# Sixteen experts sorted by token count and packed into twelve passes of column groups, their weights in one ring of nine matrices

## What was changed

Experts are ranked by their token counts on VectorE. The four with the fewest tokens get room for 64 rows, the next eight for 96, the last four for 128: 48 parts of 32 rows, four parts to a pass, so 12 passes of 128 rows. A pass that holds several experts multiplies column groups of 32, 64 or (where the four parts are not in equal halves) several groups of 32 rows, each by its own expert's matrix, into its own rows of the result. The weights go through one ring of nine matrices in the order of the passes, and each slot is free after the last pass that reads it; the expert's number is read from the ranking. Rows beyond an expert's room go to 64 further blocks that run only if some expert has too many. The ranks come one product earlier, the loops over passes are unrolled, and the diagonal gates are built near the end of the passes.

```diff
-BIG_BLOCKS = (TOK + P - 1) // P
-N_BLOCK = N_EXP * BIG_BLOCKS
+PARTS = [2] * 4 + [3] * 8 + [4] * 4
+OWNER = [r for r in range(N_EXP) for _ in range(PARTS[r])]
+N_PASS = len(OWNER) // 4
+N_MORE = N_EXP * ((TOK - 32 * PARTS[0] + P - 1) // P)
+N_BLOCK = N_PASS + N_MORE
+WRING = 9
...
-        t += [("ple_gate", i), ("ple_proj", i)]
+        t += [("ple_gate", i)]
         if i == TILE_ORDER[1]:
             t += [("rank", 0)]
+        t += [("ple_proj", i)]
...
+def pass_owners(p):
+    return OWNER[4 * p:4 * p + 4]
+
+
+def weight_order():
+
+
+    order, seen = [], set()
+    for p in range(N_PASS):
+        new = [r for r in dict.fromkeys(pass_owners(p)) if r not in seen]
+        seen.update(new)
+        order += [(r, j) for j in range(3) for r in new]
+    return order
+
+
+WEIGHTS = weight_order()
+WEIGHT_AT = {w: n for n, w in enumerate(WEIGHTS)}
+LAST_PASS = {r: p for p in range(N_PASS) for r in pass_owners(p)}
...
+        ring_w = [view(4096 * i, 4096) for i in range(WRING)]
+        silu = view(36864, D_EXP)
+        h_tok = view(37376, D_EXP)
+        xg = [view(38016 + 1024 * i, D) for i in range(2)]
+        xgT = [view(42112 + 1024 * i, KC, P) for i in range(2)]
+        y_exp = [view(44160 + 1024 * i, D) for i in range(2)]
...
-            sp.wait_ge(later_filled, lat["mix", TILE_ORDER[-1]] + 1)
-            for j in range(3):
-                load_expert_weights(0, 0, j)
-            sp.wait_ge(later_filled, len(later))
-            sp.wait_ge(dve_later, l_dve)
-            sp.wait_ge(indices_ready, 1)
-            for j in range(3):
-                load_expert_weights(0, 1, j)
-
-            load_expert_weights(1, 0, 0)
-            load_expert_weights(1, 0, 1)
-            load_expert_weights(1, 1, 0)
-            load_expert_weights(1, 1, 1)
-            load_expert_weights(1, 0, 2)
-            with sp.Fori(2, N_EXP // 2) as q:
-                load_expert_weights(q, 0, 0)
-                load_expert_weights(q, 0, 1)
-                load_expert_weights(q - 1, 1, 2)
-                load_expert_weights(q, 1, 0)
-                load_expert_weights(q, 1, 1)
-                load_expert_weights(q, 0, 2)
-            load_expert_weights(N_EXP // 2 - 1, 1, 2)
+            sp.wait_ge(seated, 1)
+            for n, (r, j) in enumerate(WEIGHTS):
+                if n == 0:
+                    sp.wait_ge(later_filled, lat["mix", TILE_ORDER[-1]] + 1)
+                if n == 5:
+                    sp.wait_ge(later_filled, len(later))
+                    sp.wait_ge(act_later, l_act)
+                    sp.wait_ge(dve_later, l_dve)
+                    sp.wait_ge(indices_ready, 1)
+                if n >= WRING:
+                    was, j_was = WEIGHTS[n - WRING]
+                    sp.wait_ge((gated_done, up_done, down_done)[j_was], LAST_PASS[was] + 1)
+                expert = sp.value_load(seats[0:1, r:r + 1], min_val=0, max_val=N_EXP - 1)
+                src = A[names[j]][0][bass.ds(expert, 1)].rearrange("o (k p) c -> p (o k) c", p=P)
+                sp.dma_start(ring_w[n % WRING].rearrange("p (k c) -> p k c", k=src.shape[1]), src).then_inc(ew_in[n % WRING], 16)
...
-            def up_product(s, j):
-                w = ew[s][j].rearrange("p (k c) -> p k c", k=KC)
+            def shares(p):
+                owners_p = pass_owners(p)
+                if len(set(owners_p)) == 1:
+                    return [(owners_p[0], slice(0, P))]
+                if owners_p[0] == owners_p[1] and owners_p[2] == owners_p[3]:
+                    return [(owners_p[2 * x], slice(64 * x, 64 * x + 64)) for x in range(2)]
+                return [(r, slice(32 * x, 32 * x + 32)) for x, r in enumerate(owners_p)]
+
+            def weights_ready(p, j):
+                for r in dict.fromkeys(pass_owners(p)):
+                    n = WEIGHT_AT[r, j]
+                    pe.wait_ge(ew_in[n % WRING], 16 * (n // WRING + 1))
+
+            def matrix(r, j):
+                return ring_w[WEIGHT_AT[r, j] % WRING].rearrange("p (k c) -> p k c", k=4 if j == 2 else KC)
+
+            def up_product(p, j):
                 for k in range(KC):
-                    mm = nc.tensor.matmul(ps[:, 2 + j, :], xgT[s][:, k, :], w[:, k, :], start=(k == 0), stop=(k == KC - 1))
+                    for r, rows in shares(p):
+                        mm = nc.tensor.matmul(ps[rows, 2 + j, :], xgT[p % 2][:, k, rows], matrix(r, j)[:, k, :],
+                                              start=(k == 0), stop=(k == KC - 1))
                 return mm
 
-            def turn_h():
-                for k in range(4):
-                    mm = nc.tensor.transpose(ps[:, 4, k * P:(k + 1) * P], h_tok[:, k * P:(k + 1) * P], ident)
...
+            def down_product(p):
+                for h in range(2):
+                    for k in range(4):
+                        for r, rows in shares(p):
+                            mm = nc.tensor.matmul(ps[rows, 5 + h, :], hT[:, k, rows],
+                                                  matrix(r, 2)[:, k, 512 * h:512 * h + 512], start=(k == 0), stop=(k == 3))
...
+            turn_x(xg[0]).then_inc(x_turned, 1)
+            for p in range(N_PASS):
+                weights_ready(p, 0)
+                pe.wait_ge(act_x, p + 1)
+                pe.wait_ge(dve_x, p + 1)
+                if p:
+                    pe.wait_ge(silu_done, p)
+                up_product(p, 0).then_inc(gated_done, 1)
+                if p:
+                    turn_hidden(p - 1)
+                weights_ready(p, 1)
+                up_product(p, 1).then_inc(up_done, 1)
+                if p + 1 < N_PASS:
+                    pe.wait_ge(xg_in[(p + 1) % 2], 16 * ((p + 1) // 2 + 1))
+                    turn_x(xg[(p + 1) % 2]).then_inc(x_turned, 1)
+                if p:
+                    finish_pass(p - 1)
+            turn_hidden(N_PASS - 1)
+            finish_pass(N_PASS - 1)
...
+            with pe.If(most > 0):
...
+                link(v.tensor_copy(e_count, bank(n, 1)[:, 0:16]))
+                link(v.scalar_tensor_tensor(out=e_key, in0=e_count, scalar=float(N_EXP), in1=expert, op0=ALU.mult, op1=ALU.add))
+                link(v.tensor_tensor(ahead, mine(e_key), other(e_key), ALU.is_gt))
+                link(v.tensor_reduce(e_place, ahead, AX_X, ALU.add))
+                link(v.tensor_tensor(ahead, other(e_place), mine(expert), ALU.is_equal))
+                link(v.tensor_tensor(ahead, ahead, other(expert), ALU.mult))
+                link(v.tensor_reduce(e_seat, ahead, AX_X, ALU.add))
+                v.tensor_copy(seats, e_seat).then_inc(seated, 1)
...
+                link(v.tensor_scalar(e_room, e_place, 4.0, None, ALU.is_ge))
+                link(v.scalar_tensor_tensor(out=e_room, in0=e_place, scalar=12.0, in1=e_room, op0=ALU.is_ge, op1=ALU.add))
+                link(v.tensor_scalar(e_room, e_room, 32.0, 64.0, ALU.mult, ALU.add))
...
+                link(v.tensor_tensor(over_by, rank, spread(e_room), ALU.subtract))
+                link(v.tensor_tensor(row, rank, spread(e_base), ALU.add))
...
             for j in range(2):
                 for i in range(NT):
                     last = v.tensor_scalar(gate_diag[:, j, i, :], ident, gates2[:, j, i:i + 1], None, ALU.mult)
             last.then_inc(diag_ready, 1)
-            expert_step(0, 0)
-            expert_step(0, 1)
-            with dve.Fori(1, N_EXP // 2 - 1) as q:
-                expert_step(q, 0)
-                expert_step(q, 1)
-            expert_step(N_EXP // 2 - 1, 0)
-            expert_step(N_EXP // 2 - 1, 1, last=True)
-            turned_hidden(N_EXP // 2 - 1, 1)
-            finish_expert(N_EXP // 2 - 1, 1)
+            turned_hidden(N_PASS - 1)
+            finish_pass(N_PASS - 1)
...
+            by_block = list_d.bitcast(U32).rearrange("(b p) o -> p (b o)", p=P)
...
```

More of the change, by code:

```diff
@@ L444, in bass_hybrid_decoder_step_kernel @@
         ln = view(38016, 4, D)
[L445 to L452, removed]
-        def routing(k):
[L456 to L467, removed]
+        ple_w = view(20480, KC, D)
+        ple_p = view(28672, 2, D)
+        p_tok = view(30720, NT, 256)
+        pT = view(32000, 2, TOK)
+        router_parts = view(33152, TOK)
+        ple_sig = [view(33728 + 1024 * i, D) for i in range(2)]
+        group_score = view(37744, NT, 4)
+        group_hot = view(37764, NT, 4)
+        pair_sums = view(37784, NT, 4, 6)
+        ahead = view(35776, N_EXP, N_EXP)
+        e_count, e_key, e_place, e_four, e_twelve, e_room, e_base, e_shift = (view(36032 + 16 * i, N_EXP) for i in range(8))
+        e_seat, e_top = view(36160, N_EXP), view(36176, 1)
+        def routing(k):
+            return view(36864 + 80 * k, NT, 16)
+        ring_w = [view(4096 * i, 4096) for i in range(WRING)]
[4 more added lines that the diff above has]
+        y_exp = [view(44160 + 1024 * i, D) for i in range(2)]
+        hT = view(46208, 4, P)
         picked = [[view(12288 + 2048 * i + 1024 * j, D) for j in range(2)] for i in range(NT)]
+        gate_diag = view(24576, 2, NT, P)
```

(273 more changed lines are left out.)

26 lines of the change are left out of this document (12 added, 14 removed).

## The computation

```python
def expert_block(args):
    toks, e = args
    xb = x2d[toks]                                   # 128 rows of 1024
    h = jax.nn.silu(xb @ w_gate[e]) * (xb @ w_up[e]) # 1024 x 512 each
    return h @ w_down[e]                             # 512 x 1024
# y[token] += gate * row, over the token's two experts
...
ple = jax.nn.sigmoid(x @ ple_gate) * (p_l @ ple_proj)
return layer_norm(x * DEEPNORM_ALPHA + ffn + ple, ln2_g, ln2_b)
```

## Where the time went without the edit

| | before |
|---|---|
| time, median of 3 runs | 1409.92 us (1408.06 to 1410.58) |
| the profiled execution's own time | 1406.56 us |
| its span in the profile | 1404.9 us |
| TensorE busy | 1352.6 us, 96% |
| gate and up products (L1402) | 226.9 us busy, 16% of the chain |
| down products (L1414) | 112.6 us busy, 8% of the chain |
| TensorE's share of the chain that ended last | 90% |
| HBM read, written | 194.41 MB, 24.27 MB |

### Its profile

How to read it: one execution, slowest core, us unless ns; L and a number is a source line. 1 busy time by engine, 2 the same in 40 slices (tenths; PEclk the granted TensorE clock), 3 DMA queues, 4 the chain that set the end, 5 groups by cost and what they waited for, 6 DMA issues and landing times.

```text
span 1404.9 us, 14932 instructions
## 1 busy us (share of the span) xinstructions
PE 1352.6 (96%) x5867; PEld 842.9 (60%) x5867; DVE 346.5 (25%) x999; ACT 235.4 (17%) x562; POOL 109.5 (8%) x178
## 2 busy tenths in 40 slices
PE   7999999999899999999899999999999999999995
PEld 4777557777666667676677764454444444444432
DVE  2130003101467842231111114441211111111106
ACT  1001000000367753241000000110000000000002
POOL 1000001001310030300000000003000000000011
PEclk8999999999899999999999999999999999999998
DMA  9963313621410055544603017320499999999525
GB/s 286 103 125 75 114 65 122 151 62 55 146 47 15 1 159 160 160 125 106 186 0 120 0 31 287 110 115 17 159 351 349 330 324 347 327 348 330 206 103 180
DMA packets 127796, 221.18 MB, mean 157 GB/s; under 512 B 19440, under 2 KB 65456, under 8 KB 127573
## 3 DMA queue, kind: packets, MB, share of 16 engines
q1 hardware_dynamic: 112710, 179.78, 38.5%
q0 software_dynamic: 15024, 40.54, 11.1%
HBM read 194.41 MB, written 24.27 MB: 156 GB/s over the span
## 4 chain that ended last, share of the span: by engine, by line
PE 90%; DVE 4%; DMA 3%; issue 1%; SPq 1%; ACT 1%; POOL 0%; DVEq 0%; POOLq 0%; ACTq 0%
PE ps L976 29%; PE ps L1402 16%; PE ps L594 9%; PE ps L1414 8%; PE ps L1276 6%; PE ps L1026 5%; PE ps L1106 3%; PE ps L1141 3%; PE ps L1117 3%; PE ps L1063 1%; DMA arena<-w_branch_nsa_dram 1%; PE ps L1396 1%; PE ps L1211 1%; DMA arena<-c_pick_dram 1%; PE ps L1251 1%
## 5 line engine op out<-in xcount | busy, mean ns | idle before, releaser
L976 PE MATMUL ps<-arena 128*128 128x288 f32 x1696 | 417.3, 409 | 5.1 <-DMA arena<-w_branch_nsa_dram 4.6
L976 PEld LDWEIGHTS ps<-arena 128*128 128x128 f32 x1696 | 323.7, 191 | 95.5 <-DMA arena<-w_branch_nsa_dram 5.0
L1402 PE MATMUL ps<-arena 128*128 128x512 f32 x512 | 226.9, 597 | 1.9 <-DVE arena L2206 1.9
L1402 PEld LDWEIGHTS ps<-arena 128*128 128x128 f32 x512 | 96.7, 192 | 117.9 <-issue 117.9
L594 PE MATMUL ps<-arena 128*128 128x512 f32 (+3 forms) x456 | 152.4, 546 | 1.9 <-DVE arena L2168 1.7
L594 PEld LDWEIGHTS ps<-arena 128*128 128x128 f32 (+1 forms) x456 | 67.4, 173 | 82.6 <-issue 81.2
L1414 PE MATMUL ps<-arena 128*128 128x512 f32 x256 | 112.6, 593 | 0.9 <-DVE arena L2209 0.9
L1276 PE MATMUL ps<-arena 128*128 128x288 f32 x384 | 99.0, 408 | 0.0
L1276 PEld LDWEIGHTS ps<-arena 128*128 128x128 f32 x384 | 70.5, 190 | 20.0 <-issue 2.8
L1414 PEld LDWEIGHTS ps<-arena 128*128 128x128 f32 x256 | 47.5, 190 | 55.2 <-issue 54.0
L1026 PE MATMUL ps<-arena 128*128 128x384 f32 (+1 forms) x192 | 63.9, 494 | 0.0
(11 more groups left out here) (244 smaller groups left out, 874.9 us busy)
## 6 DMA issues: line engine op xcount, KB each, us to landing
arena<-expert_w_gate_dram SPq DMA_DIRECT2D x16, 2048.0 KB, 9.5
arena<-expert_w_up_dram SPq DMA_DIRECT2D x16, 2048.0 KB, 8.7
arena<-expert_w_down_dram SPq DMA_DIRECT2D x16, 2048.0 KB, 9.9
arena<-w_in_dram SPq DMA_DIRECT2D x7, 1536.0 KB, 7.6
arena<-w_in_dram SPq DMA_DIRECT2D x8, 1024.0 KB, 12.2
y_d<-arena POOLq DMA_DIRECT2D x16, 512.0 KB, 8.5
arena<-w_in_dram SPq DMA_DIRECT2D x3, 2048.0 KB, 15.1
arena<-x_prompt_dram SPq DMA_DIRECT2D x8, 512.0 KB, 8.3
```

Source lines behind the costliest of these rows:

```text
L976: mm = nc.tensor.matmul(bank(n, b)[:, 0:HALF], lhs(k), rhs[:, k, b * HALF:(b + 1) * HALF], start=(k == 0), stop=(k == chunks - 1))
L1402: mm = nc.tensor.matmul(ps[:, 2 + j, :], xgT[s][:, k, :], w[:, k, :], start=(k == 0), stop=(k == KC - 1))
```

## Expected

TensorE was taken to set the pace, the weight stream close behind. Of 88 us removed the stream gives back some 36, saving about 50, with the tail unchanged: 1358 us, range 1338 to 1378.

## Measured

New time over old: 0.9897, so faster.

The kernel took 1394.28 us (median of 4 runs, 1389.6 to 1397.25) beside 1408.99 us before (1407.4 to 1410.58): a ratio of 0.9897, 95% interval 0.9876 to 0.9918. It is faster by about 1%, and outside the range that was forecast.

The account below looks back on a forecast made before the run.

Parts of the forecast that it names:

- The gain on TensorE: Expert passes: 4 of 16 removed, 4 x 21.9 = 88 us of TensorE, if column groups with different weights run side by side.
- the row from the sample attention: Sample attention: 64 products of 32 columns by 256 took 4.33 us, 68 ns each; basis for pricing split passes as whole.
- the term for what the weight stream gives back: Expert passes: the uneven weight stream gives back some 36 of the 88 us, leaving about 50 saved.
- the seventh pass's gate weights: Seventh pass: its gate weights, the 31st matrix, land near 1175 us at about 6 us a matrix.
- ring slots that wait for experts spanning two passes: Sixth pass: wants six matrices again while its ring slots wait for such experts; no separate size given.
- The rate taken for the stream: Weight loads: 368 GB/s where the queue is full, so the 103 MB left after 1003 us need 280 us.
- a floor for the last landing: End of the weight stream: the last landing comes no earlier than 1283 us.
- The end of the passes: Last passes: a bubble of 3 to 5 us from earlier diagonal gates; passes end near 1311 instead of 1360 us.
- The rival with blocks for overflowing experts: After the passes: if an expert overflows, 64 further blocks run serially, near 3900 us; slower by any way had 0.14.
- column groups run one after another: Split passes: serial groups give some 28 units instead of 16, near 1640 us; slower by any way had 0.14.

## Afterwards

### Why the prediction missed: the weight stream gave back twice what was priced

- **The gain on TensorE was right.** Four passes fewer, 4 x 21.9 = 88 us, on the condition that column groups with different weights run side by side. They do: a gate product in four groups took 7.07 us for 64 instructions, a whole one 7.03 us for 16. The Trainium skill's page "TensorE: Matmul & The Clock Gate" says under "Part 3: Packing small matmuls" that tiles of the array can hold different weights and run at the same time; the trace agrees, with 3.98 groups in the time of one. (The page means the operand that the array holds, here the token rows; that each group can also be fed another expert's matrix is what this trace adds.) The price was in part luck: the row from the sample attention on which it rested has 68 ns for 256 columns, which is 136 ns for 512, and 64 of those make 8.7 us and not 7.03.
- **The step that failed is the term for what the weight stream gives back.** The prediction summed the stream by its rate, about 6 us a matrix from 1003 us on, put the seventh pass's gate weights at 1175, and gave back 36 of the 88 us. TensorE could start that product only at 1199.4. It waited 53.2 us in all in front of gate and up products, and lost another 14.6 us on the six products that followed waits of 1.8 to 17.2 us (57.1 us together, against 6 x 7.08). The experts ended at 1346 us, not at 1311: 74 of the 88 us were given back.
- **What the term left out is the price of loads that wait for their slots.** With five matrices loaded before 1003, 26 at 6 us make 1159; the 16 us from there to 1175 are not worked out in the prediction and may stand for gathers and stores or for slots. With slots that nothing holds, that product started at 1155.6, so the stream by itself would have been in time. The wait for slots, for which the prediction had at most those 16 us, took 44 (1199.4 - 1155.6).
- **Main cause: the ring of nine, loaded in a fixed order, holds the stream back behind down products that come late.** A pass with two experts has six matrices, and the first three passes want 18, so nine slots do not hold what the next passes need; a load waits for a down product, which TensorE does only after the next pass's up product. The queue that issues the loads waited 139.6 us for down products; from 1172 to 1184 us the DMA engines were 2% busy, and then TensorE waited while they worked. With the same loads into slots that no product reads (all passes multiplied by one expert's three matrices) the kernel took 1350.7 us instead of 1394.3: about 44 of the lost microseconds come from holding the loads back. With a ring of eight it took 1432.1 us, and with the down product done before the up product 1364.5 us, same ring and same bytes.
- **The mechanism was named but priced wrongly.** The prediction spoke of ring slots that wait for experts spanning two passes, at the sixth pass alone. It missed three things: the same wait at the third pass (12.8 us); that a late load of the sixth pass made the fifth pass's down product late, and with it the next load; and that the queue issues in order: the seventh pass's gate matrix, whose own slot had been free since 1130.7, went out at 1184.1 behind a load whose slot was not.
- **The rate taken for the stream was not too high; it was a little low.** The prediction took 368 GB/s, gathers and stores included, and called 1283 us a floor for the last landing; with the slots free the DMA engines moved 398 GB/s over 88 us, and had carried the last matrix by 1260 us (their share was 0.00 from 1260 to 1266). The rate explains the small waits that were left in that run, 16.8 us.
- **The clock.** From 1060 to 1066 us, where TensorE did nothing, the granted clock was 0.50, its 1.2 GHz level; from 1066 to 1075, while the next product ran, it was 0.73 on average, and that product took 9.37 us. A product of the same form at the full 2.4 GHz (1.00 granted from 1130 to 1138) took 7.07. The Trainium skill's page "TensorE: Matmul & The Clock Gate" tells under "HAM oscillation — how this bites in real kernels" that waits for DMA between short runs of matmuls make each run start at the lower clock. The trace agrees: 9.3 to 9.8 us after each of the three waits of over 10 us.
- **The end of the passes** was as said, a bubble of 3 to 5 us: building the diagonal gates ahead of the last hidden rows makes TensorE wait 2.9 us, and its last product then takes 8.60 instead of 7.13 us.
- **The rival with blocks for overflowing experts** did not happen: no block beyond the twelve passes ran. Nor did column groups run one after another; for that case 12 more units of three products, 21.1 us each, would come nearer 1660 than the 1640 that was named.
- **The balance.** 87.6 us of passes, less 53.2 of waits, 14.6 of slow products and 3.4 at the end, and with 2.9 that the kernel before had lost itself at its first two experts, leaves 19. A pass with split products takes 22.6 us from one gate product to the next where nothing waits, a whole one 21.9; eight such passes take some 5 more. 13.5 us came out between the first and the last expert product, so about 1 us stays unexplained. What follows the last expert product kept its 45 us. How the 44 us divide between the number of slots and the order of issue was not measured, and no ring of ten and no other order of loads was run.

### What to carry to other kernels

When fewer passes read the same weights, the next limit need not be bytes over bandwidth. Write down, for each load, which product frees its slot and what stands before that product and before that load in its queue. A slot that is freed late can cost the whole landing of the next load (12 to 16 us here), and the delay is passed on. Releasing early was worth 30 us here (the down product first), the ninth slot 38 us. Look for stretches in which the compute engine and the DMA engines take turns: they tell loads that are held back from a lack of bandwidth.

### What the runs showed of the hardware that was not expected

- 32-column groups, each with its own weights and its own moving float32 data, ran at 3.98 times the rate of one: 64 in 7.07 us against 16 in 7.03 us. In the sample attention of the kernel before, the 256-column form had given 68 ns an instruction where a quarter of the full price would be some 55 ns (439 / 2 / 4).
- A matrix of 2 MB took 17 to 20 us from issue to landing (medians), 9 to 10 us before. A longer landing does not mean a lower rate: with slots that nothing holds and up to six loads under way it took 21 to 23 us, while the DMA engines moved 398 GB/s from 1089 to 1177 us, where the kernel before had 334. After a load had been held back, several came out together, and the one that TensorE waited for landed 12 to 16 us after its issue.
